# Layer 2's projections as plain fp32 matmuls from a ring of 12 weight panels, with six convolution tiles on VectorE and two on GpSimd

## The chip, the cores and the metric

The kernel runs on the 8 cores of one Trainium2 chip, each with its own inputs and with no exchange between them. The metric is the device time in microseconds of the slowest core. "Half clock" and "full clock" below are TensorE's two granted levels, 1.2 and 2.4 GHz; the profile writes them as 0.50 and 1.00.

## What is computed

One inference step of a streaming encoder with two layers, D_MODEL = 1024, on 16 meta and 512 prompt frames and on 64 frames of a running stream. Cut to the parts that matter here, a layer is:

```python
xn = rmsnorm(x, p['norm1_g'])
proj = xn @ p['w_in']
q, k, v, sc_b, sc_c, sc_h, cf_a, cf_gate, gate_pre = jnp.split(proj, IN_SPLITS, axis=-1)
y_attn, new_k, new_v = attend(q, k, v, p['attn_sinks'])          # after partial rotary of q and k
y_attn = y_attn @ p['w_attn_out']
sc_conv, new_sc = causal_dwconv(sc_c * sc_h, sc_hist, p['sc_conv_w'])          # 3 taps
y_sc = (sc_b * sc_conv) @ p['w_sc_out']
glu = cf_a * jax.nn.sigmoid(cf_gate)
cf_conv, new_cf = causal_dwconv(glu, cf_hist, p['cf_conv_w'])                  # 31 taps
y_cf = jax.nn.silu(layernorm(cf_conv, p['cf_ln_g'], p['cf_ln_b'])) @ p['w_cf_out']
g_attn, g_sc, g_cf = jnp.split(jax.nn.sigmoid(gate_pre + p['b_gate']), 3, axis=-1)
x = x + (g_attn * y_attn + g_sc * y_sc + g_cf * y_cf) @ p['w_o']
h = rmsnorm(x, p['norm2_g']) @ p['w_up']
h, new_ffn = causal_dwconv(h, ffn_hist, p['ffn_conv_w'])                       # 3 taps
hg, hu = jnp.split(h, 2, axis=-1)
x = x + (jax.nn.silu(hg) * hu) @ p['w_down']
```

## The kernel before

**Split of the work.** Each core computes its own stretch of frames, kept with channels on the 128 partitions and frames along the free axis, in 8 channel tiles. Layer 1 needs a wide halo and works on 258 frames in most projections. Layer 2 works on 78 (80 for two projections of the short convolution, 136 for the GLU pair, 256 for k and v, 76 for the down-projection).

**Panels.** Every projection is cut into panels: all weights for one tile of 128 output channels, 128 x 1024 fp32, 512 KB. There are 174 panels in a layer, in one hand-written list, `STEPS`, which every engine's program follows: 16 of the GLU pair (`cg`, `ca`), `k`, `v`, 8 `q`; then the attention units (16 in layer 2) with the 24 panels of the short convolution between them; then `ga`/`wa` and `gs`/`ws` (16 each), with the layer norm of the 31-tap convolution in three steps behind `ws` 3, 5 and 6; `gc`/`wc` (16), `wo` (8), a norm, and the feed-forward part in thirds of 8, 8 and 6 tiles: `ug`/`uu` panels, then 8 down-projection panels (`d0`, `d8`, `d16`).

**A panel's way.** SyncE's queue loads it into one of 4 buffers `w_raw` (line 383) as soon as the panel four places ahead has been lowered. ScalarE rounds it to fp32r, `w_hi` (line 581); VectorE, or GpSimd for some, subtracts for the rest, `w_lo` (lines 805 and 428). Activations are held as a high and a low part too. In layer 1, TensorE makes three fp32r matmuls for each of 8 input tiles (lines 479 to 481). In layer 2 (`doubled`) the high and low activations stand side by side in the moving operand, padded to 2 x 128 columns, so that two matmuls of 256 columns do (lines 476 and 477), and VectorE adds the two halves of the product, `halves_sum` (line 845), from which the further work reads. `k` and `v` in layer 2 are done as in layer 1. Each `ug` and `uu` panel has one more fp32 matmul of 2 columns (line 485). Three PSUM banks take the panels in turn.

**The 31-tap convolution.** It is split by channel tile: VectorE does tiles 0 to 3 with one instruction a tap (line 813), spread over the panels from `q` to `ws` 2 by `tap_share`; GpSimd does tiles 4 to 7 with two a tap (lines 421 and 424), in one run from the step `values` on, right behind the q panels. TensorE reads all eight tiles at the first layer norm step (line 504), and again, squared, at the second (line 511).

**Plain fp32 matmuls before.** They are the sums of squares (lines 497, 504, 511), the scores (line 547), probabilities times values (line 571) and the 2-column one. Each shows in the trace as two loads of weights (LDWEIGHTS, engine PEld) and two MATMUL records.

Of the kernel before, what the change touches and what calls it, by code (L numbers as in the profile page):

```python
# [39 lines left out]
XW = (448, 392)  # L40
# [138 lines left out]
def encoder(nc, at, weights, xt, vecs, consts, trig, masks, types, sinks, xmask, sel, kcache, vcache, ck, cv,  # L179
# [5 lines left out]

    S = Signals(nc, ctx, at)
# [5 lines left out]
    xn, branch = sb("xn_hi_lo", [128, KT, 2, XW[0]], F32R), sb("branch_hi_lo", [128, KT, 2, MAIN[0]], F32R)  # L192
# [3 lines left out]
    comb = sb("halves_sum", [128, COMBS, GLU_N[1]])  # L196

# [6 lines left out]
    raw = sb("w_raw", [128, RAWS, KT * 128])  # L204
    wh, wl = sb("w_hi", [128, WS, KT * 128], F32R), sb("w_lo", [128, WS, KT * 128], F32R)
# [54 lines left out]
    def operand(l, kind):  # L260

        if kind in ("cg", "ca"):
            n = GLU_N[l]
        elif kind in ("k", "v"):
            return xn, 0, KV_N[l], KT, (l, 1)
        elif kind in ("sc", "sh"):
            n = SC_N[l]
        elif kind in ("wa", "ws", "wc", "wo"):
            return branch, B0[l], MAIN[l], KT, (l, {"wa": "attn", "ws": "sc", "wc": "cf", "wo": "mix"}[kind])
        elif kind[0] == "d":  # L270
            return branch, B0[l] + S_H, MAIN[l] - S_H, dict(THIRDS)[int(kind[1:])], (l, kind)
# [21 lines left out]
    def tap_share(l):  # L293
# [5 lines left out]
        todo, share = taps(range(POOL_TILES)), {}  # L299
# [13 lines left out]
    def doubled(l, kind):  # L313
        return l > 0 and kind not in ("k", "v")

    def emptied(p):

        l, kind, m = PANEL_LIST[p]
        return ("halves", p) if doubled(l, kind) else used(p)

    def product(l, kind, p, n):

        return (comb[:, p % COMBS, 0:n], ("halves", p)) if doubled(l, kind) else (PS[:, p % BANKS, 0:n], ("panel", p))

# [45 lines left out]
    def _(sp):  # L370
# [4 lines left out]
        for p in range(RAWS):  # L375
            sp.dma_start(raw[:, p, :], weights[p, :, :]).then_inc(*up(f"raw_in{p}", p, 16))
# [10 lines left out]
    def _(pool):  # L387
# [5 lines left out]
        for step, l, a, b, *p in STEPS:  # L393
# [897 lines left out]
```

## Time and profile before

| | us |
|---|---|
| median of 3 runs | 1283.78 |
| lowest and highest | 1281.73, 1333.58 |
| span of the profiled execution, slowest core (core 5) | 1282.4 |
| spans of the eight cores in it | 1266.6 to 1282.4 |
| TensorE, matmul busy | 1098.0 |
| VectorE busy | 899.3 |
| ScalarE busy | 632.8 |
| GpSimd busy | 619.8 |

The span is that from a core's first to its last instruction; 1.4 us lie between it and the median. Busy times are sums over the span, and matmul records overlap one another, so the start-to-start distance of two records tells more of TensorE's pace than the length of one. Layer 1's last panels end near 730 us, layer 2's norm follows, and from about 745 us on everything belongs to layer 2.

### The profile page before, as it was taken

To read this page: it belongs to the slowest core of one execution; us is meant where nothing else is said; L and a number is where in the kernel's file an instruction comes from. 1 tells how busy PE (TensorE), PEld (TensorE's weight loads), DVE (VectorE), ACT (ScalarE), POOL (GpSimd) and SP (SyncE) were. 2 spreads that over 40 slices of the span, in tenths; PEclk is the share of its full clock that TensorE was granted. 3 is DMA by queue.
4 is the path that set the end of the run, shared out by engine and by line. 5 is a ranking of instruction groups with operands and counts; after the bars stand their busy time and mean duration, and the time that the engine had idled before them with its cause. 6 is when DMAs were issued, how large, how long until landed. Compare 5 with 4: busy or idle time off the path is not lost.

```text
span 1282.4 us, 21139 instructions; the slowest of 8 cores (1266.6 to 1282.4 us)
## 1 busy us (share of the span) xinstructions
PE 1098.0 (86%) x7712; PEld 992.8 (77%) x7712; DVE 899.3 (70%) x1722; ACT 632.8 (49%) x1231; POOL 619.8 (48%) x589
## 2 busy tenths in 40 slices
PE   4997899999979888999999679699987777878774
PEld 1997667768878887999999569577876776878774
DVE  3559646648984455766748979887896676878784
ACT  4434445554345544644535355466544654545452
POOL 1099999999600221222222516988894232232322
PEclk8899889989989898999999779899998788989897
DMA  8443322223563453545545427444467463566660
GB/s 230 123 157 116 99 67 83 83 66 115 139 176 107 146 165 116 156 157 167 177 157 175 149 67 252 142 146 135 149 212 191 130 215 132 183 196 197 199 197 27
DMA packets 52492, 189.02 MB, mean 147 GB/s; under 512 B 6358, under 2 KB 6673, under 8 KB 52388
## 3 DMA queue, kind: packets, MB, share of 16 engines
q1 hardware_dynamic: 51268, 185.45, 46.6%
q0 software_dynamic: 1120, 2.21, 0.6%
q8 instruction: 62, 1.02, 0.3%
q14 instruction: 42, 0.34, 0.1%
HBM read 186.70 MB, written 1.06 MB: 146 GB/s over the span
## 4 chain that ended last, share of the span: by engine, by line
PE 49%; DVE 22%; POOL 14%; issue 5%; ACT 5%; DMA 4%; SPq 0%; POOLq 0%; DVEq 0%; ACTq 0%
PE ps L479 12%; PE ps L480 11%; PE ps L481 11%; POOL tap_products L421 7%; POOL acc_short L424 6%; DVE w_lo L805 6%; PE ps L476 4%; PE ps L477 4%; DMA w_raw<-in_weights 2%; DVE acc_short L813 2%; DVE tmp L954 2%; PE ps L571 2%; ACT w_hi L581 2%; PE ps L547 1%; DMA frame_mask<-in_xmask 1%
## 5 line engine op out<-in xcount | busy, mean ns | idle before, releaser
L581 ACT ACTIVATE w_hi<-w_raw 128x1024 fp32r<-128x1024 f32 x348 | 364.8, 1053 | 206.1 <-PE ps L481 135.7
L428 POOL TENSOR_TENSOR w_lo<-w_raw,w_hi 128x1024 fp32r<-128x1024 f32 x67 | 168.2, 2510 | 544.6 <-ACT w_hi L581 544.6
L805 DVE TENSOR_TENSOR w_lo<-w_raw,w_hi 128x1024 fp32r<-128x1024 f32 x281 | 348.3, 1240 | 98.6 <-ACT w_hi L581 97.7
L479 PE MATMUL ps<-xn_hi_lo,w_hi 128*128 128x258 f32 (+4 forms) x960 | 287.4, 299 | 18.3 <-DVE xn_hi_lo L1004 15.7
L480 PE MATMUL ps<-xn_hi_lo,w_hi 128*128 128x258 f32 (+4 forms) x960 | 278.8, 290 | 0.0
L481 PE MATMUL ps<-xn_hi_lo,w_lo 128*128 128x258 f32 (+4 forms) x960 | 277.4, 289 | 0.0
L476 PE MATMUL ps<-xn_hi_lo,w_hi 128*128 128x256 f32 (+1 forms) x928 | 243.3, 299 | 25.1 <-DVE xn_hi_lo L1004 10.3
L421 POOL TENSOR_SCALAR tap_products<-glu,vec 128x258 f32<-128x258 f32 (+1 forms) x240 | 243.1, 1013 | 0.0
L477 PE MATMUL ps<-xn_hi_lo,w_lo 128*128 128x256 f32 (+1 forms) x928 | 234.3, 289 | 0.0
L476 PEld LDWEIGHTS ps<-xn_hi_lo,w_hi 128*128 128x128 f32 x928 | 182.2, 196 | 36.4 <-issue 19.0
L479 PEld LDWEIGHTS ps<-xn_hi_lo,w_hi 128*128 128x128 f32 x960 | 185.8, 194 | 30.8 <-issue 24.0
L424 POOL TENSOR_TENSOR acc_short<-acc_short,tap_products 128x258 f32<-128x258 f32 (+1 forms) x240 | 187.5, 781 | 36.2 <-POOL tap_products L421 1.2
L480 PEld LDWEIGHTS ps<-xn_hi_lo,w_hi 128*128 128x128 f32 x960 | 186.5, 194 | 0.3
L481 PEld LDWEIGHTS ps<-xn_hi_lo,w_lo 128*128 128x128 f32 x960 | 186.4, 194 | 0.3
L477 PEld LDWEIGHTS ps<-xn_hi_lo,w_lo 128*128 128x128 f32 x928 | 182.8, 197 | 0.0
L476 PE MATMUL ps<-branch_hi_lo,w_hi 128*128 128x256 f32 x432 | 120.3, 311 | 39.7 <-DVE branch_hi_lo L1034 18.4
L479 PE MATMUL ps<-branch_hi_lo,w_hi 128*128 128x258 f32 (+1 forms) x432 | 128.9, 298 | 24.0 <-DVE branch_hi_lo L1034 16.4
L480 PE MATMUL ps<-branch_hi_lo,w_hi 128*128 128x258 f32 (+1 forms) x432 | 126.4, 293 | 0.0
L481 PE MATMUL ps<-branch_hi_lo,w_lo 128*128 128x258 f32 (+1 forms) x432 | 125.7, 291 | 0.0
L476 PEld LDWEIGHTS ps<-branch_hi_lo,w_hi 128*128 128x128 f32 x432 | 91.2, 211 | 42.5 <-DVE branch_hi_lo L819 18.8
L477 PE MATMUL ps<-branch_hi_lo,w_lo 128*128 128x256 f32 x432 | 116.9, 302 | 0.0
L813 DVE SCALAR_TENSOR_TENSOR acc_short<-glu,vec,acc_short 128x258 f32<-128x258 f32 (+1 forms) x240 | 110.4, 505 | 0.0
(143 smaller groups left out, 1548.9 us busy)
## 6 DMA issues: line engine op xcount, KB each, us to landing
w_raw<-in_weights SPq DMA_DIRECT2D x348, 512.0 KB, 4.2
x_layer<-in_xt SPq DMA_DIRECT2D x4, 448.0 KB, 10.2
vec<-in_vecs SPq DMA_DIRECT2D x1, 808.0 KB, 17.3
cos_sin<-in_trig POOLq DMA_DIRECT2D x1, 448.0 KB, 10.4
cos_sin<-in_trig POOLq DMA_DIRECT2D x1, 392.0 KB, 3.6
out_y<-x_layer POOLq DMA_DIRECT2D x8, 39.0 KB, 1.8
out_cf_out<-glu POOLq DMA_DIRECT2D x2, 120.0 KB, 7.7
frame_mask<-in_xmask SPq DMA_DIRECT2D x1, 168.0 KB, 17.1
```

The source lines that it names most:

```text
L421: GP.tensor_scalar(part, src, w, None, ALU.mult).then_inc(*up("tap_part", (l, m, k)))
L424: GP.tensor_tensor(dst, dst, part, ALU.add).then_inc(*up("tap_late", (l, m, k)))
L428: GP.tensor_tensor(wl[:, q % WS, :], raw[:, q % RAWS, :], f(wh[:, q % WS, :]), ALU.subtract).then_inc(*up(*lowered(q)))
L476: T.matmul(out, wh[:, p % WS, ch], rhs[:, k, :, x], start=k == 0, stop=False)
L477: end = T.matmul(out, wl[:, p % WS, ch], rhs[:, k, :, x], start=False, stop=last)
L479: T.matmul(out, wh[:, p % WS, ch], rhs[:, k, 0, x], start=k == 0, stop=False)
L480: T.matmul(out, wh[:, p % WS, ch], rhs[:, k, 1, x], start=False, stop=False)
L481: end = T.matmul(out, wl[:, p % WS, ch], rhs[:, k, 0, x], start=False, stop=last)
L571: end = T.matmul(PS[r, B_OUT, :], vals[0:w, r], PT[0:w, j, :], start=j == 0, stop=j == len(tiles) - 1)
L581: A.activation(wh[:, p % WS, :], raw[:, p % RAWS, :], ACT.Copy).then_inc(*up("w_hi", p))
L805: V.tensor_tensor(wl[:, p % WS, :], raw[:, p % RAWS, :], f(wh[:, p % WS, :]), ALU.subtract).then_inc(*up("w_lo", p))
L813: inst = V.scalar_tensor_tensor(dst, src, col(l, "cfw", m * CF_K + k), dst, ALU.mult, ALU.add)
```

## The change

Three things are changed.

1. **Matmuls.** In layer 2 each panel is 8 plain fp32 matmuls (6 in `d16`) of its true width, 78 columns in most, straight from the loaded fp32 weights and from activations kept whole (`xn_whole`, `branch_whole`, or the short convolution's and the merge's own tiles). Rounding, lowering, the high and low split of activations and the sum of halves are gone there. Products are read from PSUM.
2. **Ring.** The space of `w_raw`, `w_hi` and `w_lo` becomes `w_slots`, 12 panels. Layer 1 uses it as before; a layer 2 panel is loaded when the panel 12 places ahead has been multiplied. `d16` panels load 768 of 1024 columns, in layer 1 too, where they are also rounded and lowered at that width.
3. **Convolution.** `DVE_TILES = (4, 6)`: in layer 2 VectorE does tiles 0 to 5 and GpSimd tiles 6 and 7; layer 1 stays at 4 and 4.

```diff
@@ -64,12 +64,11 @@
 
 
 RAWS, WS, AHEAD = 4, 4, 3
+SLOTS = RAWS + 2 * WS
 BANKS = 3
 GLU_ORDER = (4, 5, 6, 7, 0, 1, 2, 3)
 GATHER_TO, GATHER_AFTER = (5, KT), (5, KT - 1)
-POOL_TILES = 4
-COMBS = 4
-FULL_RATE = 256
+DVE_TILES = (4, 6)
 B_SCORE, B_TURN, B_OUT = (3, 4), (5, 6), 7
 SWAP = [p ^ (ROT // 2) if p < ROT else p for p in range(32)]
 
@@ -146,6 +145,20 @@
 PANEL_LIST = [(s[1], s[2], s[3]) for s in STEPS if s[0] == "panel"]
 
 
+def tiles_in(kind):
+
+    return dict(THIRDS)[int(kind[1:])] if kind[0] == "d" else KT
+
+
+def slot_of(p):
+
+    if p < PANELS:
+        return p % RAWS
+    first = [p0 % RAWS for p0 in range(PANELS - RAWS, PANELS)]
+    order = first + [at + s for s in first for at in (RAWS, RAWS + WS)]
+    return order[(p - PANELS) % SLOTS]
+
+
...
@@ -201,8 +219,10 @@
     G = sb("glu", [128, KT, GLU_N[0]])
 
     room = sb("acc_short", [128, 2 * KT * MAIN[0]])
-    raw = sb("w_raw", [128, RAWS, KT * 128])
-    wh, wl = sb("w_hi", [128, WS, KT * 128], F32R), sb("w_lo", [128, WS, KT * 128], F32R)
+    wslot = sb("w_slots", [128, SLOTS, KT * 128])
+    raw = wslot[:, 0:RAWS, :]
+    wh = over(nc.sbuf_base - 4 * 2 * WS * KT * 128, "w_hi", [128, WS, KT * 128], F32R)
+    wl = over(nc.sbuf_base - 4 * WS * KT * 128, "w_lo", [128, WS, KT * 128], F32R)
     KB = sb("keys", [128, KV_N[0] + WINDOW])
     VT = sb("v_channels", [128, KV_N[0]])
...
+        if kind in ("wa", "wc") or kind[0] == "d":
+            return bw[:, k, c0:c0 + n]
+        return xw[:, k, c0:c0 + n]
+
+    def whole_ready(kind, k):
+
+        if kind == "wa":
+            return "out_hi", (1, len(BLOCKS[1]) - 1, 1)
+        if kind == "ws":
+            return "short_out", (1, "sb", k)
+        if kind == "wc":
+            return "ln_silu", (1, k)
+        if kind == "wo":
+            return "merged", (1, "wc", k)
+        if kind[0] == "d":
+            return "ff_prod", (1, int(kind[1:]) + k)
+        return "operand", (operand(1, kind)[3], k)
...
@@ -296,7 +341,7 @@
               {"q": 3, "sc": 3, "sh": 2, "sb": 2, "ga": 3, "wa": 3, "gs": 2, "ws": 2})[l]
         panels = [s[4] for s in STEPS if s[0] == "panel" and s[1] == l and s[2] in of and (s[2] not in ("gs", "ws") or s[3] < LN_AFTER[0])
                   for _ in range(of[s[2]])]
-        todo, share = taps(range(POOL_TILES)), {}
+        todo, share = taps(range(DVE_TILES[l])), {}
         for i, p in enumerate(panels):
             share.setdefault(p, []).extend(todo[i * len(todo) // len(panels):(i + 1) * len(todo) // len(panels)])
...
+
+        return 128 * tiles_in(PANEL_LIST[p][1])
+
+    def slot_free(p):
+
+        if p < PANELS:
+            return lowered(p - RAWS)
+        i = p - PANELS
+        if i < RAWS:
+            return lowered(PANELS - RAWS + i)
+        if i < SLOTS:
+            return "panel", PANELS - RAWS + (i - RAWS) // 2
+        return "panel", p - SLOTS
+
+    def out_done(l, blk, kv):
+
+        return ("out_hi" if l else "out_lo"), (l, blk, kv)
 
     def used(p):
...
         sp.dma_start(sl[:, :], sel).then_inc(*up("sel_in", 0, 16))
         sp.dma_start(snk[:, :], sinks).then_inc(*up("sinks_in", 0, 16))
         for p in range(RAWS, DEPTH * PANELS):
-            sp.wait_ge(*upto(*lowered(p - RAWS)))
-            sp.dma_start(raw[:, p % RAWS, :], weights[p, :, :]).then_inc(*up(f"raw_in{p % RAWS}", p, 16))
+            i, w = slot_of(p), width(p)
+            sp.wait_ge(*upto(*slot_free(p)))
+            sp.dma_start(wslot[:, i, 0:w], weights[p, :, 0:w]).then_inc(*up(f"w_in{i}", p, 16))
 
...
@@ -456,33 +510,36 @@
         for step, l, a, b, *rest in STEPS:
             if step == "panel":
                 p = rest[0]
-                rhs, c0, n, nk, src = operand(l, a)
-                both = doubled(l, a)
-                w = max(n, FULL_RATE // 2) if both else n
-                pe.wait_ge(*upto(*lowered(p)))
+                c0, n, nk, src = operand(l, a)
+                if l == 0:
+                    pe.wait_ge(*upto(*lowered(p)))
+                else:
+                    pe.wait_ge(*upto(f"w_in{slot_of(p)}", p))
                 if p >= BANKS:
-                    pe.wait_ge(*upto(*emptied(p - BANKS)))
-                out = PS[:, p % BANKS, 0:2 * w].rearrange("p (h n) -> p h n", h=2) if both else PS[:, p % BANKS, 0:n]
+                    pe.wait_ge(*upto(*used(p - BANKS)))
+                out = PS[:, p % BANKS, 0:n]
+                rhs = branch if a in ("wa", "ws", "wc", "wo") or a[0] == "d" else xn
                 for k in range(nk):
+                    ch = slice(128 * k, 128 * k + 128)
+                    x = slice(c0, c0 + n)
+                    last = k == nk - 1 and a not in ("ug", "uu")
+                    if l:
+
+                        if src not in started:
+                            pe.wait_ge(*upto(*whole_ready(a, k)))
+                        end = T.matmul(out, wslot[:, slot_of(p), ch], whole(a, k), start=k == 0, stop=last)
+                        continue
                     if src not in started and a == "wa":
-                        pe.wait_ge(*upto("out_lo", (l, len(BLOCKS[l]) - 1, 1)))
+                        pe.wait_ge(*upto(*out_done(l, len(BLOCKS[l]) - 1, 1)))
                     elif src not in started:
                         pe.wait_ge(*upto("operand_lo", (src, k)))
-                    ch = slice(128 * k, 128 * k + 128)
-                    x = slice(c0 + n - w, c0 + n)
-                    last = k == nk - 1 and a not in ("ug", "uu")
-                    if both:
-
-                        T.matmul(out, wh[:, p % WS, ch], rhs[:, k, :, x], start=k == 0, stop=False)
-                        end = T.matmul(out, wl[:, p % WS, ch], rhs[:, k, :, x], start=False, stop=last)
-                    else:
-                        T.matmul(out, wh[:, p % WS, ch], rhs[:, k, 0, x], start=k == 0, stop=False)
-                        T.matmul(out, wh[:, p % WS, ch], rhs[:, k, 1, x], start=False, stop=False)
-                        end = T.matmul(out, wl[:, p % WS, ch], rhs[:, k, 0, x], start=False, stop=last)
+                    T.matmul(out, wh[:, p % WS, ch], rhs[:, k, 0, x], start=k == 0, stop=False)
+                    T.matmul(out, wh[:, p % WS, ch], rhs[:, k, 1, x], start=False, stop=False)
+                    end = T.matmul(out, wl[:, p % WS, ch], rhs[:, k, 0, x], start=False, stop=last)
                 if a in ("ug", "uu"):
 
                     m = b + FT * (a == "uu")
-                    end = T.matmul(PS[:, p % BANKS, w - 66:w - 64], ident, col(l, "ffg", m * S_H, S_H), start=False, stop=True)
+                    end = T.matmul(PS[:, p % BANKS, n - 66:n - 64], ident, col(l, "ffg", m * S_H, S_H), start=False, stop=True)
                 started.add(src)
...
                 else:
+                    if l:
+                        act.wait_ge(*upto("merged", (l, "wa", KT - 1)))
                     for m in range(KT):
                         act.wait_ge(*upto("ln_scaled", (l, m)))
-                        A.activation(acc(l)[:, m, :], acc(l)[:, m, :], ACT.Silu, bias=col(l, "lnb", m), scale=col(l, "lng", m)).then_inc(*up("ln_silu", (l, m)))
+                        if l == 0:
+                            A.activation(acc(l)[:, m, :], acc(l)[:, m, :], ACT.Silu, bias=col(l, "lnb", m), scale=col(l, "lng", m)).then_inc(*up("ln_silu", (l, m)))
+                            continue
+                        for c0, w, o in conv_pieces(l):
+                            end = A.activation(bw[:, m, B0[l] + o:B0[l] + o + w], acc(l)[:, m, c0:c0 + w], ACT.Silu, bias=col(l, "lnb", m), scale=col(l, "lng", m))
+                        end.then_inc(*up("ln_silu", (l, m)))
             elif step == "gather":
 
...
@@ -831,19 +902,9 @@
                 p = rest[0]
                 if late:
                     product_lo(*late.pop())
-                n = operand(l, a)[2]
-                ps, there = product(l, a, p, n)
-                if not doubled(l, a):
-                    following(p)
-                else:
-
-                    w = max(n, FULL_RATE // 2)
-                    dve.wait_ge(*upto("panel", p))
-                    if p - COMBS >= PANELS:
-                        dve.wait_ge(*upto(*used(p - COMBS)))
-                    halves = PS[:, p % BANKS, 0:2 * w].rearrange("p (h n) -> p n h", h=2)
-                    V.tensor_reduce(ps, halves[:, w - n:w, :], AX.X, ALU.add).then_inc(*up("halves", p))
-                    following(p)
+                n = operand(l, a)[1]
+                ps, there = PS[:, p % BANKS, 0:n], ("panel", p)
+                following(p)
                 free = used(p)
                 if a == "ca":
                     dve.wait_ge(*upto(*there))
@@ -949,6 +1010,10 @@
                     if a == "uu":
                         dve.wait_ge(*upto("ff_silu", (l, b)))
                         dve.wait_ge(*upto(*free))
+                        if l:
+                            to = bw[:, b - third_of(b), B0[l] + S_H:]
+                            V.tensor_tensor(to, tmp[:, 2 * (b % 2), 0:w], o, ALU.mult).then_inc(*up("ff_prod", (l, b)))
+                            continue
                         if b >= 2:
                             dve.wait_ge(*upto("operand_lo", ((l, f"d{third_of(b - 2)}"), b - 2 - third_of(b - 2))))
```

**TensorE, end of `wo` and start of `ug`/`uu` in layer 2.** Names in brackets are the signals waited for: `mixed`, `halves` and `ff_conv` free a PSUM bank, `w_lo` and `w_in` stand for weights. Before:

```order
L497 MATMUL ps<-squares,con 128x78 [waits sq] x2
L476 MATMUL ps<-xn_hi_lo,w_hi 128x256 [waits operand_lo,halves,w_lo]
L477 MATMUL ps<-xn_hi_lo,w_lo 128x256
L476 MATMUL ps<-xn_hi_lo,w_hi 128x256 [waits operand_lo]
...
L485 MATMUL ps<-vec,con 128x2
L476 MATMUL ps<-xn_hi_lo,w_hi 128x256 [waits halves,w_lo_pool]
```

And now:

```order
L554 MATMUL ps<-squares,con 128x78 [waits sq] x2
L530 MATMUL ps<-xn_whole,w_slots 128x78 [waits operand,mixed,w_in5]
L530 MATMUL ps<-xn_whole,w_slots 128x78 [waits operand] x7
L542 MATMUL ps<-vec,con 128x2
L530 MATMUL ps<-xn_whole,w_slots 128x78 [waits mixed,w_in9]
```

Sixteen fp32r matmuls of 256 columns become eight fp32 matmuls of 78 columns, and the wait for lowered weights becomes one for the load.

**VectorE, the `ug`/`uu` pairs of layer 2.** `ff_tap` and `ff_conv` mark the two later taps of the feed-forward convolution. Before:

```order
L845 TENSOR_REDUCE halves_sum<-ps 128x78 [waits mixed,panel]
L805 TENSOR_TENSOR w_lo<-w_raw,w_hi 128x1024 [waits w_hi]
L946 SCALAR_TENSOR_TENSOR tmp<-halves_sum,vec,tmp 128x76 [waits ffn_tail]
L948 SCALAR_TENSOR_TENSOR tmp<-halves_sum,vec,tmp 128x76 [waits ff_tap]
L954 TENSOR_TENSOR tmp<-tmp 128x76 [waits ff_conv,ff_silu]
L819 TENSOR_TENSOR branch_hi_lo<-tmp,branch_hi_lo 128x76 [waits ff_hi]
```

And now:

```order
L1007 SCALAR_TENSOR_TENSOR tmp<-ps,vec,tmp 128x76 [waits ffn_tail]
L1009 SCALAR_TENSOR_TENSOR tmp<-ps,vec,tmp 128x76 [waits ff_tap]
L1007 SCALAR_TENSOR_TENSOR tmp<-ps,vec,tmp 128x76 [waits ffn_tail]
L1009 SCALAR_TENSOR_TENSOR tmp<-ps,vec,tmp 128x76 [waits ff_tap]
L1015 TENSOR_TENSOR branch_whole<-tmp 128x76 [waits ff_conv,ff_silu]
```

The sum of halves, the lowering and the split of the product are gone; two taps a panel and one product a pair stay.

**VectorE, the q panels of layer 2**, from the rotation's sums to the next panel. Before:

```order
L893 TENSOR_TENSOR q_then_merged<-tmp 128x64
L813 SCALAR_TENSOR_TENSOR acc_short<-glu,vec,acc_short 128x106 [waits tap] x3
L845 TENSOR_REDUCE halves_sum<-ps 128x78 [waits q_copy,panel]
L805 TENSOR_TENSOR w_lo<-w_raw,w_hi 128x1024 [waits w_hi]
L884 STREAM_SHUFFLE tmp<-tmp 128x78 [waits q_rot,q_copy]
```

And now:

```order
L954 TENSOR_TENSOR q_then_merged<-tmp 128x64
L884 SCALAR_TENSOR_TENSOR acc_short<-glu,vec,acc_short 128x106 [waits tap] x4
L945 STREAM_SHUFFLE tmp<-tmp 128x78 [waits q_rot,q_copy]
L947 TENSOR_TENSOR tmp<-tmp,cos_sin 128x78 [waits q_part]
```

Four taps now stand between two rotations, where there were two or three taps, a sum of halves and a lowering.

## Rows read from the trace of the kernel before

**Rows 1.** The page: the span's header and the busy times of engines.

```profile
span 1282.4 us, 21139 instructions; the slowest of 8 cores (1266.6 to 1282.4 us)
PE 1098.0 (86%) x7712; PEld 992.8 (77%) x7712; DVE 899.3 (70%) x1722; ACT 632.8 (49%) x1231; POOL 619.8 (48%) x589
```

**Rows 2.** Busy time by stage of layer 2, then the first loads; last columns: clock, DMA share, GB/s.

```profile
core 5: us, PE busy (x) PEld busy (x) DVE busy (x) ACT busy (x) POOL busy (x), PEclk, DMA share, GB/s
758.10:795.50 37.40, 36.87 (x293) 36.24 (x292) 34.95 (x61) 19.70 (x27) 21.54 (x15) 1.00 0.72 230
795.50:826.40 30.90, 20.24 (x134) 18.00 (x133) 25.16 (x86) 12.72 (x23) 27.47 (x43) 0.83 0.48 157
826.40:908.30 81.90, 79.55 (x494) 59.93 (x494) 66.59 (x161) 51.75 (x109) 73.59 (x114) 1.00 0.43 137
908.30:975.20 66.90, 58.25 (x423) 53.53 (x422) 60.99 (x146) 33.16 (x51) 60.83 (x78) 0.95 0.64 195
975.20:1079.00 103.80, 75.29 (x546) 72.43 (x545) 67.41 (x137) 54.30 (x100) 24.59 (x13) 0.87 0.58 175
1079.00:1130.20 51.20, 39.50 (x302) 38.61 (x302) 41.23 (x91) 29.56 (x72) 13.76 (x6) 0.93 0.51 157
1130.20:1151.00 20.80, 19.43 (x143) 19.43 (x144) 14.92 (x25) 8.75 (x9) 5.68 (x3) 0.84 0.59 191
1151.00:1195.00 44.00, 33.68 (x275) 32.76 (x273) 37.60 (x73) 25.49 (x63) 14.02 (x6) 1.00 0.66 202
1195.00:1215.00 20.00, 18.91 (x137) 18.91 (x138) 14.75 (x25) 8.82 (x10) 5.39 (x3) 0.83 0.62 189
1215.00:1248.90 33.90, 26.18 (x211) 25.40 (x210) 27.65 (x56) 19.42 (x49) 10.16 (x5) 0.96 0.65 207
1248.90:1282.40 33.50, 16.65 (x99) 15.67 (x98) 15.59 (x36) 7.50 (x14) 9.17 (x10) 0.70 0.09 29
10.00:23.00 13.00, 7.88 (x12) 3.20 (x12) 3.50 (x3) 7.90 (x11) 0.00 (x0) 1.00 0.98 310
```

**Rows 3.** VectorE's groups of instructions by shape, 745 to 1282 us.

```profile
L805 DVE TENSOR_TENSOR w_lo<-w_raw,w_hi 128x1024 fp32r<-128x1024 f32 x136 | 167.1, 1229 | 11.3 <-ACT w_hi L581 10.4
L813 DVE SCALAR_TENSOR_TENSOR acc_short<-glu,vec,acc_short 128x106 f32<-128x106 f32 x120 | 40.6, 383 | 0.0
L845 DVE TENSOR_REDUCE halves_sum<-ps 128x78 f32<-128x156 f32 x116 | 36.3, 314 | 35.5 <-PE ps L477 32.9 <-PE ps L485 2.0 <-issue 0.2
L954 DVE TENSOR_TENSOR tmp<-tmp 128x76 f32<-128x76 f32 x22 | 21.2, 964 | 3.2 <-ACT tmp L670 1.3
```

**Rows 4.** GpSimd's groups by shape: the two instructions of a tap in layer 2.

```profile
L421 POOL TENSOR_SCALAR tap_products<-glu,vec 128x106 f32<-128x106 f32 x120 | 95.0, 791 | 0.0
L424 POOL TENSOR_TENSOR acc_short<-acc_short,tap_products 128x106 f32<-128x106 f32 x120 | 76.9, 641 | 18.1 <-POOL tap_products L421 0.6
```

**Rows 5.** The timeline of weight loads: plain fp32 matmuls run closely, at either clock.

```profile
970.85 1.42 PEld L504 LDWEIGHTS ps<-acc_short,con 128*128 128x128 f32 x12
...
1084.26 0.54 PEld L485 LDWEIGHTS ps<-vec,con 128*128 128x128 f32 x2
...
1087.07 0.31 PEld L485 LDWEIGHTS ps<-vec,con 128*128 128x128 f32 x2
```

**Rows 6.** The timeline of matmuls: eight plain ones of 258 columns in layer 1.

```profile
382.28 3.65 PE L504 MATMUL ps<-acc_short,con 128*128 128x258 f32 x16
```

**Rows 7.** Busy time around the second layer norm step, columns as in rows 2.

```profile
986.90:993.70 6.80, 4.33 (x16) 3.58 (x16) 0.00 (x0) 3.58 (x10) 0.00 (x0) 0.50 0.52 199
993.70:997.00 3.30, 3.30 (x17) 3.30 (x17) 0.00 (x0) 2.51 (x3) 0.00 (x0) 0.50 0.00 0
997.00:1007.20 10.20, 8.01 (x67) 7.81 (x66) 8.20 (x17) 6.40 (x12) 2.50 (x1) 1.00 0.49 155
```

**Rows 8.** Core 3, the same place: the last plain matmuls, and what follows.

```profile
980.00:983.40 3.40, 3.36 (x13) 2.58 (x12) 0.00 (x0) 1.89 (x7) 0.00 (x0) 0.50 0.51 183
983.40:986.80 3.40, 3.40 (x18) 3.40 (x17) 0.00 (x0) 2.78 (x3) 0.00 (x0) 0.50 0.00 0
```

More of the change, by code:

```diff
@@ L184, in sb, with over @@
         return ctx.enter_context(nc.sbuf_tensor(name, shape, dt))
+    def over(start, name, shape, dt):
+        return nc.alloc_sbuf_tensor_at(name, shape, dt, offset=start)
     S = Signals(nc, ctx, at)
@@ L264, in operand @@
         elif kind in ("k", "v"):
-            return xn, 0, KV_N[l], KT, (l, 1)
+            return 0, KV_N[l], KT, (l, 1)
         elif kind in ("sc", "sh"):
@@ L306, in pool_lowers, with width @@
         l, kind, _ = PANEL_LIST[p]
-        return p > AHEAD and p % 3 == 2 and (kind in ("gc", "wc", "wo", "ug", "uu") or kind[0] == "d" or l > 0 and kind in ("cg", "ca"))
+        return l == 0 and p > AHEAD and p % 3 == 2 and (kind in ("gc", "wc", "wo", "ug", "uu") or kind[0] == "d")
     def lowered(p):
         return ("w_lo_pool" if pool_lowers(p) else "w_lo"), p
[L313 to L323, printed above, removed]
+    def width(p):
+        return 128 * tiles_in(PANEL_LIST[p][1])
[10 more added lines that the diff above has]
+        return ("out_hi" if l else "out_lo"), (l, blk, kv)
     def used(p):
@@ L409, in _ @@
             if step == "values":
-                pool.wait_ge(*upto("glu_given", (l, POOL_TILES)))
-                n, todo = CF_OUT[l], taps(range(POOL_TILES, KT))
+                pool.wait_ge(*upto("glu_given", (l, 4)))
+                n, todo = CF_OUT[l], taps(range(DVE_TILES[l], KT))
                 for i, (m, k) in enumerate(todo):
@@ L424, in _ @@
                     GP.tensor_tensor(dst, dst, part, ALU.add).then_inc(*up("tap_late", (l, m, k)))
-            if step == "panel" and p[0] + AHEAD < DEPTH * PANELS and pool_lowers(p[0] + AHEAD):
+            if step == "panel" and p[0] + AHEAD < PANELS and pool_lowers(p[0] + AHEAD):
                 q = p[0] + AHEAD
+                w = width(q)
                 pool.wait_ge(*upto("w_hi", q))
-                GP.tensor_tensor(wl[:, q % WS, :], raw[:, q % RAWS, :], f(wh[:, q % WS, :]), ALU.subtract).then_inc(*up(*lowered(q)))
+                GP.tensor_tensor(wl[:, q % WS, 0:w], raw[:, q % RAWS, 0:w], f(wh[:, q % WS, 0:w]), ALU.subtract).then_inc(*up(*lowered(q)))
             if step == "panel" and a == "sb" and b == KT - 1:
@@ L699, in _ @@
                     act.wait_ge(*upto("ln_scaled", (l, KT - 1)))
+                elif l == DEPTH:
+                    act.wait_ge(*upto("operand", ((l - 1, 2), KT - 1)))
                 elif l:
@@ L758, in _ @@
                         act.wait_ge(*upto("panel", l * PANELS - 1))
-                    A.activation(bh[r, :, B0[l] + oc:B0[l] + oc + on], PS[r, B_OUT, :].rearrange("p (t n) -> p t n", t=KT)[:, :, qo:qo + on],
+                    to = bw[r, :, B0[l] + oc:B0[l] + oc + on] if l else bh[r, :, B0[l] + oc:B0[l] + oc + on]
+                    A.activation(to, PS[r, B_OUT, :].rearrange("p (t n) -> p t n", t=KT)[:, :, qo:qo + on],
                                       ACT.Copy).then_inc(*up("out_hi", (l, blk, kv)))
-            elif step == "split":
+            elif step == "split" and l == 0:
                 before = {"sc": "wa", "cf": "ws", "mix": "wc"}[a]
@@ L821, in following @@
         def following(p):
-            if p + AHEAD < DEPTH * PANELS and not pool_lowers(p + AHEAD):
+            if p + AHEAD < PANELS and not pool_lowers(p + AHEAD):
                 weights_lo(p + AHEAD)
@@ L833, in _ @@
                     product_lo(*late.pop())
-                n = operand(l, a)[2]
-                ps, there = product(l, a, p, n)
-                if not doubled(l, a):
-                    following(p)
-                else:
-                    w = max(n, FULL_RATE // 2)
-                    dve.wait_ge(*upto("panel", p))
-                    if p - COMBS >= PANELS:
-                        dve.wait_ge(*upto(*used(p - COMBS)))
-                    halves = PS[:, p % BANKS, 0:2 * w].rearrange("p (h n) -> p n h", h=2)
-                    V.tensor_reduce(ps, halves[:, w - n:w, :], AX.X, ALU.add).then_inc(*up("halves", p))
-                    following(p)
+                n = operand(l, a)[1]
+                ps, there = PS[:, p % BANKS, 0:n], ("panel", p)
+                following(p)
                 free = used(p)
@@ L986, in _ @@
                 g = "g1" if a == 1 else "g2"
+                if l:
+                    for m in range(KT):
+                        V.scalar_tensor_tensor(xw[:, m, XW[l] - n:XW[l]], norm_src(l, a, m), col(l, g, m), rstd[:, 0:n], ALU.mult, ALU.mult).then_inc(*up("operand", ((l, a), m)))
+                    continue
                 def scaled(m):
@@ L1016, in _ @@
                 n = a - LAG - 1
-                if n >= 0 and n % 4 == 3:
+                if l == 0 and n >= 0 and n % 4 == 3:
                     blk, u = divmod(n, UNITS)
@@ L1025, in _ @@
                     V.tensor_tensor(bl[r, :, c], src, f(bh[r, :, c]), ALU.subtract).then_inc(*up("out_lo", (l, blk, kv)))
-            elif step == "split":
+            elif step == "split" and l == 0:
                 for m in range(KT):
```

48 lines of the change are left out of this document (29 added, 19 removed).

## The prediction

> **What bounds the kernel now.** I read the page's busy times first [rows 1]: TensorE is the busiest engine, with VectorE behind it, and no single one fills the span. A mean over stages with different limits says little, so I then cut layer 2 into its stages [rows 2]. In the GLU pair and in attention (the first and third row) matmuls fill 37 of 37 and 80 of 82 us. In the `ug`/`uu` stages (51, 44 and 34 us for 16, 16 and 12 panels) TensorE is busy for 77% of the time and VectorE for 81% to 85%: there the lowering of weights, at 1.23 us each, and the sums of halves, at 0.31 us, set the pace [rows 3]. In the down-projection stages (21 and 20 us for 8 panels) TensorE is full again. In the stretch 826 to 975 us GpSimd is nearly full too (74 of 82 and 61 of 67 us): its 124 taps of 1.43 us [rows 4] end just before the layer norm. So TensorE, VectorE and GpSimd take turns. The third column from the end is the granted clock: 0.83 to 1.00 in all these stages, since dense 256-column matmuls follow each fall.
>
> **What goes.** In layer 2 VectorE loses 136 lowerings (167 us) and 156 sums of halves (about 49 us by the 0.314 us of [rows 3]), ScalarE its 174 roundings, GpSimd its share of lowerings and 62 of the taps (62 x 1.43 = 89 us). VectorE gets 62 taps of 0.38 us (24 us). Per q panel VectorE then has about 1.0 us of rotation and 4 taps at a third of a us each, some 2.3 us; per `ug` panel two taps and half a product, under 1 us. The 0.96 us mean of that product [rows 3] holds instances slowed beside GpSimd's lowering and should come down. GpSimd has 62 taps left, 89 us from about 785 us on, and ends near 875 us, ahead of the layer norm. None of these engines bounds layer 2 any more except VectorE in the q panels. In layer 1 only 8 panels a quarter narrower change: I take nothing for that, at most 3 us.
>
> **What TensorE's new panel costs.** This is the term that decides. Before, a panel is 16 records 0.119 us apart, 1.9 us (panel rows of the first stage: 293 records in 36.9 us, 0.126 with its 272-column ones [rows 2]). Now it is 8 plain matmuls, each of two loads and two MATMUL records. The trace has no such run of 78 columns, so I bound it by its neighbours. Six matmuls of 106 columns take 1.42 us for 12 loads, the last of them 0.19 long: 0.112 us a record. The 2-column matmul takes the same: two loads in 0.31 us, so the second begins 0.12 us after the first [rows 5]. From 2 to 106 columns the spacing is that of the loads, and 78 lies between. At 258 columns it is 3.65 us for 16 records, 0.22 us [rows 6], which is the stream's own time: 0.85 ns a column, so 78 columns would need only 0.07. A panel at full clock is therefore 16 x 0.11 = 1.76 us, hardly less than before.
>
> At half clock the 2-column matmul has two loads in 0.54 us, the last 0.33 long: 0.21 us a record [rows 5]. The load's spacing doubles with the clock. A panel at half clock is 16 x 0.213 = 3.41 us, a `ug` or `uu` panel with its extra matmul 18 x 0.213 = 3.83, a six-tile panel 12 x 0.213 = 2.56. By the Trainium skill, "TensorE: Matmul & The Clock Gate", section "LDWEIGHTS (loading the stationary operand)", a load takes its columns divided by 1.2 in ns, 107 ns for 128 at any clock; then a panel would cost 1.7 us always and layer 2 would be fast whatever the clock. At full clock the rows agree (0.11), at half clock they show 0.21, and the measurement decides.
>
> **Which clock.** Every stage boundary at which TensorE idles for some us now ends in half clock. What brings it back in each case is a stretch of 256-column matmuls back to back. The sharpest place is the second layer norm step [rows 7]: eight plain matmuls of 106 columns (16 records) end the stretch up to 993.7 us at half clock and the clock stays; then 17 records of 256 columns fill 993.7 to 997.0 us, and from 997.0 it is full. Core 3 shows the same [rows 8]: 13 records of mostly plain matmuls in 3.4 us and no return; 18 records of 256 columns, and then it returns. In those plain records the array streams for less of the time than it waits for loads, and at 78 columns it streams less still: twice 0.07 us = 0.13 of each 0.21 us. I take it that a run of 78-column plain matmuls at half clock does not bring the clock back. The evidence is thin, since the loads of those matmuls fill only 2.58 of the 3.40 us on core 3 [rows 8]: they had gaps between them, which a panel's would not.
>
> **The sum, by stage, for that case.** Operands for the first panel are ready some 5 us sooner (one instruction a tile instead of three). GLU pair: 136 columns stream as densely as before, so the clock returns after about two panels: 16 x 1.9 + 2 x 1.7 = 34 us, then `k` and `v` at 256 columns, 16 x 2 x 0.217 = 7, ending near 787; q 8 x 2.3 = 18 and 3 us to the first unit: 808, before 826: **-18**. There TensorE waits on VectorE and the clock falls. Attention took 82 us [rows 2], with 24 panels in it; the scores (384 columns) and probabilities times values (512) stream densely and should bring the clock back, by the first product with values, six units in. Six units at half clock cost about 4 us each more than the 5.1 they take now, 24 panels save 3: 82 + 22 - 3 = 101, **+19**. At the end of attention TensorE waits for the last unit, the clock falls, as it does now (0.95 over the stage that follows [rows 2]), and then only 78-column work follows up to the end. 24 panels `ga` to `ws` 3: 24 x 3.41 = 82 against 67, **+15**. From the layer norm to the end of `wo`: 32 x 3.41 = 109, and 11 for sums of squares and their waits, 120 against 104, **+16**. The second norm: **+4**. Then `ug`/`uu`: 44 x 3.83 = 169; down: 16 x 3.41 + 8 x 2.56 = 75; together 244. Before, from 2 us after 1079 to 13 us before the end, the last five stages took 188: **+56**. The final norm and output stay. Sum: -18 + 19 + 15 + 16 + 4 + 56 = +92, less 3 for the narrower panels of both layers: **+89**. On the profiled 1282.4 us that is a span of 1371, and with the 1.4 us to the median 1373 us. At these rates loads (3.4 us a panel against 1.7 that the first loads' 310 GB/s allow [rows 2]) and evacuation are hidden; if the cover went, at 1.76 us a panel, loads would be 0.05 us from being the bound.
>
> Bounds of this case: all of attention at half clock, +40 (10 more units at 4), 1413. Attention and the panels up to the layer norm at full clock, -22 and -36 (24 panels at 1.9), 1315.
>
> **Rivals.** **(A) The clock recovers.** If back-to-back plain matmuls of any width bring it back, panels cost 1.76 to 2.0 us. Then: first unit at 808; attention 79; 24 panels at 1.9 = 46 and 2 of waiting; 32 panels at 1.8, sums and one idle stretch, 70 with the norm; `ug`/`uu` 44 x 1.98 = 87, down 16 x 1.76 + 8 x 1.3 = 39, 5 for the start at half clock; the end 13. 808 + 79 + 48 + 70 + 131 + 13 = 1149, so about 1150 us. For it: the clock is near 1.00 wherever TensorE is busy [rows 2], in attention's mix of plain matmuls and panels too, and no panel waits for lowered weights any more. Against: rows 7 and 8. The page named above says in Part 1 that the throttled state is the default and activity releases it; by that rule a busy TensorE recovers, which is this rival; rows 7 and 8 put in doubt that plain matmuls do it. **(B) Full clock until the second norm, half after it.** TensorE idles there for certain (about 3 us for its sums and operands). Up to the norm as in A, 1005, then 244 at half clock, and the end 13 with 6 for the norm: about 1269 us, no change. For it: the falls before that point are less sure than this one. Against: the layer norm step had 6 us of idleness before, and the end of attention a fall. **(C) VectorE or the ring binds instead.** At 2.3 us a q panel VectorE does bind, but only for 8 panels. Loads bind only in A, where all eight cores would want 298 GB/s of the 310 seen: up to 20 us on A, 1170.
>
> **How the numbers follow.** My forecast 0.66 (1315 to 1413, likeliest 1373); A with C 0.20 (1150 to 1170); B 0.12 (1255 to 1285); other 0.02. The range that leaves out A reaches from B's lower end to the bound with attention at half clock: 1258 to 1413, which holds about 0.79. A measurement of this kernel tells apart some 2%, here 26 us: faster by more than that needs A, 0.20; within it B, 0.12; slower the rest, 0.68.
>
> **What would show it.** Right: granted clock near 0.50 in the `ug`/`uu` and down stages throughout, loads 0.21 us apart, 3.8 us between gates of `ug` panels, VectorE half idle there, the ring always full (SyncE waiting for `panel`), 0 us of TensorE waiting for GpSimd's taps. Wrong: a clock back at 1.00 within a few us of the first `ug` panels, loads 0.11 us apart, and those stages at 35 us for 16 panels; that is A. A load spacing at 78 columns other than between the 2- and 106-column ones would break the panel term itself. A clock that falls only at the norm is B.

## The result, and the profile after

The changed kernel takes 1326.93 us in the median of 4 runs (1326.21 to 1328.34), the kernel before 1282.76 us (4 runs). The ratio is 1.036, with a 95% interval of 1.034 to 1.038. It is slower, as forecast, by 44 us where the forecast of 1373 us meant 89. One of the four runs of the kernel before, at 1333.58 us, was a disturbed one, 4% above the other three, and the ratio leaves it out. The profiled execution of the changed kernel took 1328.34 us, and its span is 1326.6 us on core 3, against 1282.4 us on core 5 before [rows 1].

The page of the changed kernel: the header, the busy times, three lines of the span cut into 40 slices (digits are tenths; PEclk is the granted clock), and the shares of the chain that ended last.

```profile
span 1326.6 us, 19985 instructions; the slowest of 8 cores (1317.0 to 1326.6 us)
...
PE 1225.5 (92%) x7696; PEld 1128.9 (85%) x7696; DVE 623.9 (47%) x1400; ACT 442.4 (33%) x995; POOL 407.8 (31%) x431
...
PE   3997999999798988999996899999999999999996
DVE  3559556559975457747578353345410121011111
PEclk8899879999898998999998895699955555555555
...
PE 81%; DVE 11%; ACT 2%; DMA 2%; issue 2%; SPq 0%; POOL 0%; ACTq 0%; DVEq 0%; POOLq 0%
```

The work that was to go has gone. Over the whole span VectorE is busy for 275 us less than in [rows 1], ScalarE for 190 and GpSimd for 212. TensorE is busy for 127.5 us more, with nearly the same number of records (7696 for 7712). The slices say where: in the last ones VectorE stands at 1 tenth, TensorE at 9 and the clock at 5.

Busy time by stage of layer 2 on core 3, the same stages as in [rows 2]. Columns: stretch, its length, busy time and count of each engine (PE, PEld, DVE, ACT, POOL), granted clock, DMA share, GB/s.

```profile
734.00:796.00 62.00, 54.61 (x418) 53.35 (x418) 27.84 (x111) 9.18 (x26) 33.70 (x69) 0.94 0.72 216
796.00:850.00 54.00, 52.50 (x182) 39.61 (x183) 17.17 (x63) 11.68 (x32) 25.83 (x54) 0.50 0.26 84
850.00:906.00 56.00, 56.00 (x356) 41.36 (x354) 24.43 (x98) 21.53 (x59) 2.51 (x4) 1.00 0.46 143
906.00:949.00 43.00, 43.00 (x385) 42.87 (x384) 23.06 (x98) 5.48 (x14) 0.06 (x1) 1.00 0.89 258
949.00:1065.80 116.80, 113.05 (x563) 111.75 (x562) 14.84 (x63) 20.72 (x52) 0.00 (x0) 0.54 0.49 163
1065.80:1127.30 61.50, 61.49 (x289) 61.50 (x289) 11.91 (x44) 8.27 (x38) 0.00 (x0) 0.50 0.40 129
1127.30:1154.60 27.30, 27.30 (x130) 27.30 (x129) 2.47 (x10) 0.54 (x3) 0.00 (x0) 0.50 0.49 153
...
1289.60:1326.60 37.00, 24.21 (x112) 23.79 (x112) 7.02 (x28) 4.25 (x13) 4.85 (x9) 0.50 0.03 10
```

From 1065.8 us on TensorE has no idle time until its last panel. Before, it idled for nearly a quarter of the `ug`/`uu` stages, waiting for lowered weights, and still they took 51 us for 16 panels [rows 2]; now they take 61.5. The changes, stage by stage, forecast beside measured:

| stage | before, us | after, us | forecast | measured |
|---|---|---|---|---|
| from the start to the first attention unit | 826.4 | 797.5 | -18 | -29 |
| attention | 81.9 | 108.5 | +19 | +27 |
| the 24 panels `ga` to `ws` 3 | 66.9 | 43.0 | +15 | -24 |
| layer norm step to the first `ug` panel | 105.8 | 116.8 | +20 | +11 |
| five last panel stages and the end | 201.4 | 260.8 | +56 | +59 |
| sum | 1282.4 | 1326.6 | +92, less 3 | +44 |

The fourth forecast takes the prediction's +16 and +4 together. The measured column compares core 5 before with core 3 after, the slowest of each. The mean of the eight spans went from 1274.9 to 1322.9 us, 48 us.

The price of a panel stands in the timeline of weight loads, core 3. Columns: start, length, engine, what, count. First at full clock:

```profile
920.42 1.87 PEld L530 LDWEIGHTS ps<-xn_whole,w_slots 128*128 128x128 f32 x16
922.21 0.97 PEld L530 LDWEIGHTS ps<-branch_whole,w_slots 128*128 128x128 f32 x8
```

And the same at half clock, in a `ug` stage:

```profile
1100.29 3.53 PEld L530 LDWEIGHTS ps<-xn_whole,w_slots 128*128 128x128 f32 x16
1103.70 0.55 PEld L542 LDWEIGHTS ps<-vec,con 128*128 128x128 f32 x2
1104.13 3.53 PEld L530 LDWEIGHTS ps<-xn_whole,w_slots 128*128 128x128 f32 x16
```

From start to start, 16 loads take 1.79 us at full clock (922.21 less 920.42) and 3.41 us at half (1103.70 less 1100.29). A `ug` panel with its extra matmul takes 3.84 us (1104.13 less 1100.29).

### The profile page after: what moved, and what is told of

The parts are those of the page before. It is cut to its first block, busy times and chain, and to the rows that moved or that the text cites. A ratio compares the mean times of both kernels' runs of the same rounds, so it can differ in the third digit from the quotient of the medians.

```text
span 1326.6 us, 19985 instructions; the slowest of 8 cores (1317.0 to 1326.6 us)
## 1 busy us (share of the span) xinstructions
PE 1225.5 (92%) x7696; PEld 1128.9 (85%) x7696; DVE 623.9 (47%) x1400; ACT 442.4 (33%) x995; POOL 407.8 (31%) x431
## 4 chain that ended last, share of the span: by engine, by line
PE 81%; DVE 11%; ACT 2%; DMA 2%; issue 2%; SPq 0%; POOL 0%; ACTq 0%; DVEq 0%; POOLq 0%
PE ps L530 36%; PE ps L536 11%; PE ps L537 11%; PE ps L538 11%; DVE acc_short L884 3%; PE ps L628 3%; PE ps L604 3%; DVE w_lo L876 2%; PE ps L614 2%; PE ps L542 1%; DMA vec<-in_vecs 1%; PE ps L602 1%; PE ps L554 1%; PE ps L603 1%; DMA w_slots<-in_weights 1%
## 5 line engine op out<-in xcount | busy, mean ns | idle before, releaser
L530 PE MATMUL ps<-xn_whole,w_slots 128*128 128x78 f32 (+3 forms) x1888 | 338.4, 357 | 6.4 <-DVE xn_whole L1054 6.4
L530 PEld LDWEIGHTS ps<-xn_whole,w_slots 128*128 128x128 f32 x1888 | 327.5, 267 | 13.6 <-issue 12.6
L536 PE MATMUL ps<-xn_hi_lo,w_hi 128*128 128x258 f32 (+3 forms) x944 | 283.1, 300 | 20.2 <-DVE xn_hi_lo L1071 18.2
L537 PE MATMUL ps<-xn_hi_lo,w_hi 128*128 128x258 f32 (+3 forms) x944 | 274.2, 290 | 0.0
L538 PE MATMUL ps<-xn_hi_lo,w_lo 128*128 128x258 f32 (+3 forms) x944 | 274.0, 290 | 0.0
L639 ACT ACTIVATE w_hi<-w_slots 128x1024 fp32r<-128x1024 f32 (+1 forms) x174 | 182.2, 1048 | 149.2 <-PE ps L538 132.7
L876 DVE TENSOR_TENSOR w_lo<-w_slots,w_hi 128x1024 fp32r<-128x1024 f32 (+1 forms) x143 | 175.2, 1225 | 84.3 <-ACT w_hi L639 84.1
L536 PEld LDWEIGHTS ps<-xn_hi_lo,w_hi 128*128 128x128 f32 x944 | 183.1, 194 | 32.0 <-issue 25.9
L537 PEld LDWEIGHTS ps<-xn_hi_lo,w_hi 128*128 128x128 f32 x944 | 183.6, 194 | 0.4
L538 PEld LDWEIGHTS ps<-xn_hi_lo,w_lo 128*128 128x128 f32 x944 | 183.0, 194 | 0.3
L482 POOL TENSOR_TENSOR w_lo<-w_slots,w_hi 128x1024 fp32r<-128x1024 f32 (+1 forms) x31 | 72.6, 2341 | 291.2 <-ACT w_hi L639 291.2
L477 POOL TENSOR_TENSOR acc_short<-acc_short,tap_products 128x258 f32<-128x258 f32 (+1 forms) x180 | 139.1, 773 | 27.3 <-POOL tap_products L474 1.2
L530 PE MATMUL ps<-branch_whole,w_slots 128*128 128x76 f32 (+1 forms) x608 | 121.7, 390 | 0.0
L884 DVE SCALAR_TENSOR_TENSOR acc_short<-glu,vec,acc_short 128x106 f32<-128x106 f32 (+1 forms) x300 | 119.6, 455 | 0.0
```

The lines of the kernel that those rows point to most:

```text
L477: GP.tensor_tensor(dst, dst, part, ALU.add).then_inc(*up("tap_late", (l, m, k)))
L482: GP.tensor_tensor(wl[:, q % WS, 0:w], raw[:, q % RAWS, 0:w], f(wh[:, q % WS, 0:w]), ALU.subtract).then_inc(*up(*lowered(q)))
L530: end = T.matmul(out, wslot[:, slot_of(p), ch], whole(a, k), start=k == 0, stop=last)
L639: A.activation(wh[:, p % WS, 0:w], raw[:, p % RAWS, 0:w], ACT.Copy).then_inc(*up("w_hi", p))
L876: V.tensor_tensor(wl[:, p % WS, 0:w], raw[:, p % RAWS, 0:w], f(wh[:, p % WS, 0:w]), ALU.subtract).then_inc(*up("w_lo", p))
L884: inst = V.scalar_tensor_tensor(dst, src, col(l, "cfw", m * CF_K + k), dst, ALU.mult, ALU.add)
```

## Experiments

No further kernel was run. All that follows rests on the two traces, and no part of the change was tried alone: where it gives a cause, the cause is argued from order and size in the traces, and not shown by taking it away. The changed kernel's trace does hold two comparisons that nearly serve as experiments, and the places at which the clock changed.

**The same instructions at both clocks.** Between 909 and 950 us, and between 970 and 1312 us, TensorE runs the same kind of panels. Busy time in these two stretches, core 3 (columns as above):

```profile
909.00:950.00 41.00, 41.00 (x370) 41.00 (x368) 23.54 (x100) 3.60 (x11) 0.00 (x0) 1.00 0.90 262
970.00:1312.00 342.00, 339.49 (x1591) 339.10 (x1591) 51.73 (x194) 38.00 (x155) 0.54 (x1) 0.50 0.39 126
```

A record takes 41.0/370 = 0.111 us in the first stretch and 342/1591 = 0.215 in the second. Loads and operands are not what stretches it: the DMA engines moved 262 GB/s at the faster pace and only 126 at the slower, and TensorE idles for 2.5 of 342 us. It is the clock, at its 1.2 GHz level, and the other seven cores show the same (0.50, with 1557 to 1591 records in the second stretch). An estimate: the 1591 records at 0.111 us instead of 0.215 would be 165 us less, which puts the span at 1161 us, beside rival A's 1149.

**The same line at 136 and at 78 columns.** The GLU pair of the changed kernel is made of plain fp32 matmuls too, by the same line 530, but 136 columns wide. It begins at half clock, behind a wait of 4.37 us. The timeline of matmuls, then the busy time, core 3:

```profile
738.11 8.56 PE L530 MATMUL ps<-xn_whole,w_slots 128*128 128x136 f32 x43 [4.37 <-DVE xn_whole L1054]
...
742.00:744.00 2.00, 2.00 (x11) 2.00 (x11) 0.00 (x0) 0.28 (x1) 0.00 (x0) 0.50 0.00 0
744.00:746.00 2.00, 2.00 (x17) 2.00 (x17) 0.43 (x3) 0.00 (x0) 0.00 (x0) 0.90 0.77 262
746.00:748.00 2.00, 2.00 (x19) 2.00 (x19) 0.00 (x0) 0.28 (x1) 0.00 (x0) 1.00 0.58 162
```

Here the clock comes back, from 0.50 to 1.00, between 744 and 746 us, and on each of the other seven cores it comes back inside these panels too. The line, the size of the weights and the number of loads a matmul are those of the 78-column panels, and in both cases TensorE is busy without a gap, here from 740 us on. So plain fp32 matmuls as such don't keep the clock down: at 136 columns it returned, at 78 it did not in 342 us. What differs between the two is the width, and what goes with it.

**Three more changes of the clock, and what stands at each.** The timeline of matmuls, core 3; a bracket gives the idle time before the piece and what ended it. The first fall, behind the q panels:

```profile
792.33 0.38 PE L576 MATMUL ps<-con,v_channels 128*128 128x128 f32 x2
797.50 0.55 PE L602 MATMUL ps<-sinks 2*128 2x1 f32 x2 [4.78 <-DVE q_then_merged L954]
```

The return, in attention:

```profile
847.37 4.18 PE L628 MATMUL ps<-probs_turned,v_pairs 128*64 128x512 f32 x6
```

The last fall, at the second half of the layer norm step:

```profile
959.38 4.70 PE L568 MATMUL ps<-squares,con 128*128 128x106 f32 x16 [1.20 <-ACT squares L848]
963.87 3.58 PE L530 MATMUL ps<-xn_whole,w_slots 128*128 128x78 f32 x16
```

Busy time in the stretches around the first fall and the return (columns as in [rows 2]):

```profile
790.00:797.50 7.50, 2.72 (x26) 2.51 (x25) 7.29 (x34) 2.78 (x7) 6.61 (x14) 0.87 0.85 282
797.50:847.30 49.80, 49.80 (x178) 38.81 (x178) 15.34 (x55) 11.08 (x31) 24.48 (x52) 0.50 0.27 85
847.30:851.50 4.20, 4.20 (x8) 1.13 (x7) 0.40 (x2) 0.60 (x2) 0.00 (x0) 0.65 0.01 5
851.50:906.00 54.50, 54.50 (x353) 40.99 (x352) 24.43 (x98) 21.53 (x59) 2.51 (x4) 1.00 0.47 147
```

The clock falls inside a wait of 4.78 us and at the end of one of 1.20 us. On all eight cores the second fall comes within 0.1 us of the end of that wait, though the wait ends at times between 951.0 and 959.4 us. It returns inside the first product with values, six records of 512 columns: 0.50 in the 49.8 us ahead of it, 0.65 across it, 1.00 behind it, although TensorE was busy for all of the 49.8 us too. After 959.38 us no record has more than 106 columns until the end, and the clock does not return. Before the change 256-column records came next at that place, and it did [rows 7, 8].

**What stays open.** Three kernels would have told more, and weren't tried.

*The width alone.* A moving operand padded from 78 to 136 columns, at which the same line got the clock back, leaves the number of records and of loads as it is. If the width decides, the clock may return and the `ug` stages fall from 61.5 us toward 35; if something else does, 1327 us or a little more. Equally, a few dense 256-column matmuls ahead of the first `ug` panel would show whether these panels can keep a clock that is given back to them, as the panels between 851.5 and 959 us did.

*The share of each part.* The tap split of 6 to 2 came together with the plain matmuls. In the changed kernel no engine waited for a GpSimd tap. It ran its 62 taps from 757.4 to 826.1 us, 1.11 us each and not the 1.43 of [rows 4], and the layer norm step begins at 949. An estimate from these numbers: 124 taps of the old split would end near 895 us, still 54 us ahead of it. So in this kernel the new split probably hides nothing, and the taps that it gives to VectorE stand in the q panels, at whose end TensorE waits for 4.78 us. What it does alone in the kernel before stays open.

## Why the prediction was right, and where its steps missed

**What goes: right, but for GpSimd's taps.** VectorE is busy for at most 54% of a stage behind 796 us (23.06 of 43 us, from 906 on). SyncE's waits show the ring full: `panel` slots are waited for, never loads. The waits of SyncE's queue from 740 us on (engine and line, what ended the wait; us in all, times, longest):

```profile
SPq L436 <- PE ps L530: 357.5, 122, 25.4
SPq L436 <- PE ps L542: 143.4, 40, 7.3
```

TensorE's own waits in the same stretch are these four kinds only:

```profile
PE ps L602 <- DVE q_then_merged L954: 4.8, 1, 4.8
PE ps L530 <- DVE xn_whole L1054: 2.0, 1, 2.0
PE ps L568 <- ACT squares L848: 1.2, 1, 1.2
PE ps L554 <- ACT squares L749: 0.9, 2, 0.5
```

GpSimd's taps were forecast from about 785 to 875 us, at 1.43 us each. They ran from 757.4 to 826.1 us: without lowerings of its own GpSimd began as soon as the GLU tiles that it waits for were there, and both instructions of a tap are shorter than in [rows 4]. GpSimd's groups by shape, from 734 us on:

```profile
L474 POOL TENSOR_SCALAR tap_products<-glu,vec 128x106 f32<-128x106 f32 x60 | 34.3, 572 | 0.0
L477 POOL TENSOR_TENSOR acc_short<-acc_short,tap_products 128x106 f32<-128x106 f32 x60 | 25.4, 423 | 9.2 <-POOL tap_products L474 0.6
```

It cost nothing, since no engine waits for them.

**The price of a panel: right.** Forecast 1.76 us at full clock, 3.41 at half and 3.83 for a `ug` panel; measured 1.79, 3.41 and 3.84. Bounding 78 columns by the 2- and 106-column matmuls [rows 5] held, since the loads set the pace at either width. By the Trainium skill, "TensorE: Matmul & The Clock Gate", section "LDWEIGHTS (loading the stationary operand)", a load takes its columns divided by 1.2 in ns, which is 107 ns for 128. The prediction read this as holding at any clock. The trace agrees at full clock (1.79 us for 16 loads, 0.112 each) and not at half (3.41 us, 0.213 each), and the measurement decides.

**Plain 78-column matmuls don't bring the clock back: right, by a reason that doesn't hold as it was worded.** This carried the forecast, and its evidence was thin, since the records of [rows 8] had gaps between them. Now there are none, and the clock stays at 0.50 for 342 us on every core. The Trainium skill's page "TensorE: Matmul & The Clock Gate", Part 1, has activity release the throttle; by that rule, if being busy is activity, the clock would have returned, and here it did not, with TensorE busy for 339.5 of 342 us. My reason was that the array streams for less of the time than it waits for loads. My own figures for 78 columns say otherwise: it streams for 0.13 of each 0.21 us, more than it waits. That the outcome came true is in part luck. What the trace does show is that width matters: the clock returned in the 136-column panels of the GLU pair, after about two panels as forecast, and inside the 512-column product, and not in the 78-column panels. What it is about the width is not shown.

**First attention unit: -29 for -18.** VectorE set the end of the q panels, as forecast: its rotations begin 2.34 us apart (791.30, 793.63, 795.97 us), for a forecast of 2.3. TensorE ran ahead of them, 77 records in 8.76 us, then waited 4.78 us for the last rotation, and the clock fell there, as forecast. Of the 11 us of the miss 7 are the difference of cores. Layer 2's norm begins with sums of squares; the kernel before on core 3, then the changed kernel on core 3:

```profile
719.06 8.79 PE L497 MATMUL ps<-squares,con 128*128 128x392 f32 x16 [11.93 <-ACT squares L689]
...
724.92 8.82 PE L554 MATMUL ps<-squares,con 128*128 128x392 f32 x16 [8.76 <-ACT squares L749]
```

On core 5 before they begin at 732.25 us, and the mean of the eight cores is 722.3 us before and 722.0 after. So layer 1's narrower panels gained nothing that shows, where the sum had up to 3 us for those of both layers. From these sums to the first unit it is 94.2 us on core 5 before and 72.6 on core 3 after, -21.6 for -18.

**Attention: +27 for +19.** The clock came back where forecast, at the first product with values, but behind seven units and not six. The seven, that product and two panels took 58 us (797.5 to 855.2), against 55 forecast for six (by 4 us more for each, which is 24; the sum has 22). The other nine took 51 us, 5.7 each, against 5.1 forecast: most panels lay there (353 records behind 851.5 us against 178 before 847.3), where I had spread them evenly.

**The step that failed: "At the end of attention TensorE waits for the last unit, the clock falls".** It did not wait. The timeline of matmuls across that place, core 3:

```profile
903.42 2.79 PE L628 MATMUL ps<-probs_turned,v_pairs 128*64 128x512 f32 x6
906.14 2.01 PE L530 MATMUL ps<-xn_whole,w_slots 128*128 128x78 f32 x16
```

The next panel follows the last product without a gap; its operand is the normed input, long ready. Before, at this place, TensorE did wait, for the probabilities of the last unit on ScalarE. The timeline of matmuls of the kernel before, core 5:

```profile
907.82 0.55 PE L557 MATMUL ps<-con,probs 128*128 128x128 f32 x3 [2.35 <-ACT probs L729]
```

ScalarE then also rounded the weights, and it was busy for 51.75 us of attention's 82 [rows 2]; now it has 21.53 us in the last 56. I had carried the old wait into the new program, in spite of my own statement that nothing else binds there, and had not asked whose work ended it. At full clock the 24 panels took 43 us and not 82: 39 of the 45 us by which the sum was too high. The forecast's lower end, 1315 us, held this case together with all of attention at full clock; the time of 1327 us has attention half at half clock. Against the forecast of +89 the measured +44 is 45 us less, and this one step is 39 of them; the other misses (-11, +8, -9, +3, and the 3 us for narrower panels) nearly cancel, which is luck.

**Layer norm step to `ug`: +11 for +20.** The stretch from 949 to 958.2 us, at full clock still, explains nearly all of it: it holds 82 records, which at 0.213 us instead of 0.111 would take 8 us more. Then the fall came, from the middle of the step, and the rest went as forecast.

**Last stages: +59 for +56.** The 16-panel `ug` stage takes 61.5 us (16 x 3.83 = 61.3 forecast) and 8 down panels 27.3 (27.3 forecast). Most of the missing 3 us stand in the last eight panels, in the timeline of matmuls:

```profile
1294.54 0.64 PE L554 MATMUL ps<-squares,con 128*128 128x78 f32 x2
1294.97 2.76 PE L530 MATMUL ps<-branch_whole,w_slots 128*128 128x76 f32 x12
```

Six sums of squares stand between these panels, each two more records and 0.43 us (1294.97 less 1294.54), which I had left out: 6 x 0.43 = 2.6 us. The eight panels with them take 23.1 us (1289.37 to 1312.46), for 20.4 forecast.

**The rivals.** Rival A (the clock recovers, 1149 us) is refuted by the 342 us. Rival B (full clock until the second norm, half behind it, 1269 us) named the right shape, one fall late in the layer and none recovered, and had it too late: the fall came about 100 us earlier, and attention had paid for an earlier one. Rival C holds in its small form only: VectorE binds once, for 4.8 us.

## What to carry to other kernels

Price a matmul at both levels of the clock, and ask at each wait of TensorE that the change leaves what dense work follows it; plain fp32 matmuls of 78 columns kept the full clock here and never regained it, while those of 136 columns did. Taking the padding out of a matmul can cost time where the padding is what brings the clock back: a panel was worth 1.9 us before and 1.79 after at full clock, and 3.41 at half. And don't carry an old fall of the clock to the new program without asking whether the idleness that went with it is still there.

## What the runs showed of the hardware that was not expected

- Plain fp32 matmuls of 136 columns brought the clock back (0.50 until 744 us, 1.00 from 746), those of 78 columns did not in 342 us, by the same line of the kernel.
- The clock stayed full through a stretch of narrow matmuls, 906 to 959 us, and fell at the end of a wait of only 1.20 us, on all eight cores. The 106-column matmuls right behind the wait had run for at most 0.1 us by then, and those at 949 us ran at full clock. What the wait would do without the narrow matmuls ahead of it is open.
- VectorE's product of 76 columns took 0.964 us in the mean of the kernel before [rows 3] and takes 0.239 now. That mean hid two sizes: 0.24 us for 14 of the 22, and 2.20 to 2.25 us for eight, such as one that began at 1095.60 us, inside a lowering of GpSimd's that ran from 1095.34 to 1097.75. The 106-column tap went from 0.383 to 0.334 us in the mean. The groups of VectorE by shape, from 745 us on:

```profile
L884 DVE SCALAR_TENSOR_TENSOR acc_short<-glu,vec,acc_short 128x106 f32<-128x106 f32 x180 | 48.6, 334 | 0.0
...
L1015 DVE TENSOR_TENSOR branch_whole<-tmp 128x76 f32<-128x76 f32 x22 | 5.3, 239 | 3.1 <-ACT tmp L729 0.9
```

- A core loaded at 335 GB/s over 8 us, above the 310 of the first loads [rows 2], while TensorE idled only for its 1.20 us wait. The stretch on core 3:

```profile
951.00:959.00 8.00, 7.17 (x65) 7.02 (x63) 1.24 (x7) 0.97 (x4) 0.00 (x0) 1.00 0.97 335
```
